# Time mix: the key norm at full width, with its sums by one product with a matrix of ones

## What was changed

The sums of both heads come from one product of a 128 x 128 matrix of ones per head (`head_ones`) with the squares, so that each of the 128 x 512 results already holds its head's sum. The maximum, the root, the inverse and the Newton step then run on 128 x 512 instead of 128 x 8, in two tiles that stand in for small ones (`RK` and `KKN`), and `key_spread` and its eight products go. The factor -0.5 of the Newton step is folded into a copy of `k_k`, so `key_r3` goes as well. In the scan, VectorE's operations are distributed anew over the places between the state steps.

```diff
--- before.py
+++ after.py
@@ -257,10 +257,10 @@
 
 LEVELS = range(1, 6)
 DENSE = ["k", "w", "a", "r", "v", "g"]
-SIDE = ["key_sum", "key_spread", "bonus"]
+SIDE = ["key_sum", "bonus"]
 TURNED = ["V", "B", "K"]
 EARLY_ACT = ["k", "key_square", "w", "a", "blend", "decayed", "grown", "key_root", "r", "v", "g"]
-EARLY_DVE = ["sigmoid", "summed", "k2", "key_max", "key_inverse", "key_r0", "key_r1", "key_r2", "key_r3", "k_grown", "key_unit",
+EARLY_DVE = ["sigmoid", "summed", "k2", "key_max", "key_inverse", "key_r0", "key_r1", "key_r2", "key_unit", "k_grown",
              "b", "b_grown", "a_decayed", "rk", "r_decayed"]
 LAST = LEVELS[-1]
 LEVEL_PE = ["gram0", "gram1", "first", "turned", "rhs"] + [f"{w}{lv}" for lv in LEVELS for w in "AB"]
@@ -331,7 +331,7 @@
         small = SM0 + 2 * CH
         self.last = at(small, NC)
         self.tanh_spare = at(small + 40, 1)
-        self.key_root, self.key_var, self.y_root, self.y_var = (at(small + 8 + i * 8, 8) for i in range(4))
+        self.y_root, self.y_var = (at(small + 8 + i * 8, 8) for i in range(2))
         self.ident, self.ones = k.const(CR_AT, "ident"), k.const(CR_AT, "ones")
         self.eye, self.centre = k.const(CR_AT, "eye"), k.const(CR_AT, "centre")
 
@@ -462,6 +462,7 @@
         dve.tensor_scalar(k.der(0, 8), k.vec("w0", 0, 8), 0.5, None, ALU.mult)
         dve.tensor_scalar(k.der(8, 8), k.vec("a0", 0, 8), 0.5, None, ALU.mult)
         dve.tensor_scalar(k.der(16, 8), k.vec("k_a", 0, 8), -0.5, 1.0, ALU.mult, ALU.add)
+        dve.tensor_scalar(k.der(32, 8), k.vec("k_k", 0, 8), -0.5, None, ALU.mult)
         dve.tensor_scalar(k.der(24, 8), k.vec("k_a", 0, 8), 0.5, None, ALU.mult)
 
     def gate_vector(self, dve):
@@ -557,11 +558,8 @@
 
     def key_sum_tensor(self, pe, n):
         pe.wait_ge(self.early_act.sem, self.early_act.at(n, "key_square"))
-        self.side_pe.done(self.token_sums(pe, 3, self.t["SQ"]), "key_sum")
-
-    def key_spread_tensor(self, pe, n):
-        pe.wait_ge(self.early_dve.sem, self.early_dve.at(n, "key_r3"))
-        self.side_pe.done(self.token_spread(pe, 3, self.key_root), "key_spread")
+        self.side_pe.done(pe.matmul(self.k.ps[:, 3, :], self.k.const(CR_AT, "head_ones"), self.t["SQ"], start=True, stop=True),
+                          "key_sum")
 
     def bonus_tensor(self, pe, n):
         pe.wait_ge(self.early_dve.sem, self.early_dve.at(n, "rk"))
@@ -797,9 +795,7 @@
         self.dense_tensor(pe, 0, 10, 13)
         pe.wait_ge(self.masks_loaded, 16)
         self.key_sum_tensor(pe, 0)
-        self.dense_tensor(pe, 0, 13, 25)
-        self.key_spread_tensor(pe, 0)
-        self.dense_tensor(pe, 0, 25, 27)
+        self.dense_tensor(pe, 0, 13, 27)
         in_level = [(1, 0), (1, 1), (2, 1), (3, 0), (3, 1), (4, 0), (4, 1), (5, 0)]
         for n in range(PAIRS):
             more = n + 1 < PAIRS
@@ -823,8 +819,6 @@
                     self.dense_tensor(pe, n + 1, 12 + i, 13 + i)
                     if i == 1:
                         self.key_sum_tensor(pe, n + 1)
-                    if i == 4:
-                        self.key_spread_tensor(pe, n + 1)
                 last_fill(1)
 
             self.opening_tensor(pe, n)
@@ -877,7 +871,8 @@
                 ins = act.activation(t["INV"], t["CS"], ACT.Exp, scale=0.5 * EXP_HALF)
             elif name == "key_root":
                 since(V, n, "key_max")
-                ins = act.activation(self.key_root, self.key_var, ACT.Sqrt)
+                since(S, n - 1, "bonus")
+                ins = act.activation(t["RK"], t["KKN"], ACT.Sqrt)
             elif name == "r":
                 since(V, n - 1, "r_decayed")
                 ins = act.activation(t["R"], ps[:, 4, :], ACT.Copy)
@@ -994,7 +989,7 @@
 
         k, ps, t, A, V, S = self.k, self.k.ps, self.t, self.early_act, self.early_dve, self.side_pe
         by_chunk, ar = self.by_chunk, self.ar[n % 2]
-        r, v = self.key_root, self.key_var
+        r, v = t["RK"], t["KKN"]
 
         def own(name):
             dve.wait_ge(V.sem, V.at(n, name))
@@ -1019,7 +1014,7 @@
                 ins = dve.tensor_tensor(t["K2"], t["K"], t["BL"], ALU.mult)
             elif name == "key_max":
                 since(S, n, "key_sum")
-                ins = dve.tensor_scalar(v, ps[:, 3, 0:8], 1e-24, None, ALU.max)
+                ins = dve.tensor_scalar(v, ps[:, 3, :], 1e-24, None, ALU.max)
             elif name == "key_inverse":
                 ready("key_root")
                 ins = dve.reciprocal(r, r)
@@ -1032,17 +1027,14 @@
             elif name == "key_r2":
                 own("key_r1")
                 ins = dve.scalar_tensor_tensor(v, v, 3.0, r, ALU.subtract, ALU.mult)
-            elif name == "key_r3":
-                own("key_r2")
-                ins = dve.tensor_scalar(r, v, -0.5, None, ALU.mult)
             elif name == "k_grown":
                 ready("grown")
                 own("k2")
                 since(self.turned_pe, n - 1, "K")
                 ins = dve.tensor_tensor(t["KC"], t["K2"], t["INV"], ALU.mult)
             elif name == "key_unit":
-                since(S, n, "key_spread")
-                ins = dve.scalar_tensor_tensor(t["KKN"], t["K"], k.vec("k_k", n), ps[:, 3, :], ALU.mult, ALU.mult)
+                own("key_r2")
+                ins = dve.scalar_tensor_tensor(v, t["K"], k.der(n + 32), v, ALU.mult, ALU.mult)
             elif name == "b":
                 own("key_unit")
                 ins = dve.scalar_tensor_tensor(t["BN"], t["TA"], 1.0, t["KKN"], ALU.add, ALU.mult)
@@ -1175,8 +1167,8 @@
         self.start_vector(dve, small)
         self.gate_vector(dve)
         self.early_vector(dve, 0, EARLY_DVE)
-        in_scan = {0: ["summed"], 1: ["k2"], 2: ["key_max"], 3: ["key_inverse", "key_r0", "key_r1", "key_r2", "key_r3"],
-                   4: ["k_grown"], 5: ["key_unit", "b"], 6: ["b_grown"], 7: ["a_decayed", "rk"], 8: ["r_decayed"]}
+        in_scan = {0: ["summed"], 1: ["k2"], 2: ["key_max"], 3: ["key_inverse", "key_r0"], 4: ["key_r1", "key_r2"],
+                   5: ["key_unit", "k_grown"], 6: ["b", "b_grown"], 7: ["a_decayed", "rk"], 8: ["r_decayed"]}
         in_levels = {(1, 0): ["y_var", "y_inverse", "y_r0"], (1, 1): ["y_r1", "y_r2", "y_r3"], (2, 1): ["normed"],
                      (3, 0): ["biased"], (3, 1): ["gated"]}
         for n in range(PAIRS):
```

## The program it belongs to

```python
def rwkv7_time_mix(x, mu, w_rkv, ..., k_k, k_a, r_k, gn_g, gn_b, w_o):
    ...
    k = xk @ w_rkv[1]
    ...
    kk = heads(k * k_k)
    kk = kk * lax.rsqrt(jnp.maximum(jnp.sum(kk * kk, axis=-1, keepdims=True), 1e-24))
    k = k * (1 + (a - 1) * k_a)
    ...
    vec_a, vec_b = -kk, kk * a_h

    def step(S, inp):
        r_t, d_t, k_t, v_t, a_t, b_t = inp
        sa = jnp.einsum('bhij,bhj->bhi', S, a_t)
        S = (S * d_t[:, :, None, :] + sa[..., None] * b_t[:, :, None, :]
             + v_t[..., None] * k_t[:, :, None, :])
        return S, jnp.einsum('bhij,bhj->bhi', S, r_t)
    ...
```

## The kernel as it stood

| | before |
|---|---|
| time, median of 3 runs | 2243.07 us (2242.32 to 2243.24) |
| the profiled execution's own time | 2239.94 us |
| its span | 2238.1 us |
| TensorE (PE) busy | 2189.2 us, 98% |
| VectorE (DVE) busy | 1138.2 us, 51% |
| ScalarE (ACT) busy | 740.3 us, 33% |
| PE's share of the chain that ended last | 95% |
| granted TensorE clock, mean | 0.991 |

### One profiled run, no edit

One profiled execution on the slowest core, in us unless ns is written; L12 is line 12 of the kernel. 1 busy time (PEld: TensorE's weight loads), 2 busy tenths in 40 slices (PEclk: granted clock), 3 DMA queues, 4 the chain that ended last, 5 costly groups with the idle time before them and its releaser, 6 DMA issues.

```text
span 2238.1 us, 37706 instructions
## 1 busy us (share of the span) xinstructions
PE 2189.2 (98%) x14864; PEld 1496.0 (67%) x14864; DVE 1138.2 (51%) x2651; ACT 740.3 (33%) x1664; POOL 5.3 (0%) x13
## 2 busy tenths in 40 slices
PE   7999999999999999999999999999999999999997
PEld 3555555548688888855586888888646556544556
DVE  7455455534766652444247666514471666322554
ACT  2444444423323310245332333102210453214551
POOL 0000000000000000000000000000000000000000
PEclk9999999999999999999999999999999999999998
DMA  3100001012222232111212222321431111221112
GB/s 117 60 34 34 34 34 41 20 74 92 89 81 94 78 119 102 40 38 40 74 57 94 76 93 93 114 104 38 103 85 66 48 38 57 75 76 38 38 39 76
DMA packets 23216, 151.24 MB, mean 68 GB/s; under 512 B 2624, under 2 KB 2752, under 8 KB 9248
## 3 DMA queue, kind: packets, MB, share of 16 engines
q1 hardware_dynamic: 22032, 145.56, 18.2%
q0 software_dynamic: 1040, 3.64, 1.1%
HBM read 146.60 MB, written 2.59 MB: 67 GB/s over the span
## 4 chain that ended last, share of the span: by engine, by line
PE 95%; DVE 3%; ACT 1%; issue 1%; DMA 0%; DVEq 0%; SPq 0%; ACTq 0%
PE banks L2026 19%; PE banks L1474 12%; PE banks L1346 8%; PE banks L2516 5%; PE banks L1393 4%; PE banks L2368 3%; PE banks L2726 3%; PE banks L521 3%; PE banks L498 3%; PE banks L531 3%; PE banks L1996 2%; PE banks L1316 2%; PE banks L2402 2%; PE banks L633 2%; PE banks L1282 2%; PE banks L2380 2%
## 5 line engine op out<-in xcount | busy, mean ns | idle before, releaser
L2026 PE MATMUL banks<-arena 128*128 128x256 f32 x2016 | 436.4, 379 | 0.0
L2026 PEld LDWEIGHTS banks<-arena 128*128 128x128 f32 x2016 | 381.8, 189 | 55.1 <-issue 1.0
L1474 PE MATMUL banks<-arena 128*128 128x256 f32 x1232 | 267.7, 378 | 0.1
L1474 PEld LDWEIGHTS banks<-arena 128*128 128x128 f32 x1232 | 232.2, 189 | 33.9 <-issue 0.4
L1346 PE MATMUL banks<-arena 128*128 128x512 f32 x384 | 169.1, 598 | 0.0
L2081 ACT ACTIVATE arena<-banks 128x256 f32<-128x256 f32 x180 | 69.3, 385 | 298.0 <-PE banks L2026 298.0
L2241 DVE SCALAR_TENSOR_TENSOR arena<-arena 128x511 f32<-128x511 f32 (+1 forms) x144 | 108.2, 751 | 74.6 <-ACT arena L2090 57.4
L2437 ACT ACTIVATE arena<-arena 128x128 f32<-128x128 f32 (+3 forms) x192 | 101.5, 530 | 127.4 <-DVE arena L2469 127.2
L2469 DVE CUSTOM_DVE_ANT_0 arena<-banks,arena 128x256 f32<-128x256 f32 (+3 forms) x160 | 70.9, 472 | 134.8 <-PE banks L2368 134.4
L1346 PEld LDWEIGHTS banks<-arena 128*128 128x128 f32 x384 | 72.2, 191 | 92.4 <-issue 90.3
L2516 PE MATMUL banks<-arena 128*128 128x512 f32 x256 | 126.4, 622 | 3.0 <-DVE arena L1944 3.0
(11 more groups left out here) (342 smaller groups left out, 3337.8 us busy)
## 6 DMA issues: line engine op xcount, KB each, us to landing
arena<-up SPq DMA_DIRECT2D x44, 1024.0 KB, 4.8
arena<-down SPq DMA_DIRECT2D x16, 1408.0 KB, 6.2
arena<-w_mix SPq DMA_DIRECT2D x8, 1728.0 KB, 7.0
arena<-e_in SPq DMA_DIRECT2D x12, 1024.0 KB, 5.0
arena<-o_in SPq DMA_DIRECT2D x8, 1024.0 KB, 4.8
arena<-w_o SPq DMA_DIRECT2D x4, 1024.0 KB, 5.7
arena<-q SPq DMA_DIRECT2D x8, 512.0 KB, 3.4
arena<-o_attn SPq DMA_DIRECT2D x4, 1024.0 KB, 4.7
```

Of the source, the lines that this page charges most:

```text
L1474: ins = pe.matmul(ps[:, bank, LO], w[:, t, :], x[:, t, :], start=first and t == 0, stop=t == last, skip_group_check=not first)
L2026: ins = pe.matmul(out, w[:, q, :], x[:, q, :], start=start and q == 0, stop=q == 3, skip_group_check=not start)
```

## Forecast, written ahead of the run

The prediction took TensorE to set the pace where the change acts, with VectorE's queue delaying its state step. Seven pairs lose 7.5 us and the first regains 2.5 us: +5 us, 2248 us, range 2244 to 2253.

## On the chip

The edit hardly moved the run time (+0.31%).

| | before | after |
|---|---|---|
| median | 2242.32 us (13 runs, 2235.93 to 2244.51) | 2247.44 us (13 runs, 2244.63 to 2252.26) |
| the profiled execution's own time | 2239.94 us | 2252.26 us |
| its span | 2238.1 us | 2250.5 us |
| PE busy, DVE busy | 2189.2, 1138.2 us | 2190.9, 1176.7 us |
| granted TensorE clock, mean | 0.991 | 0.987 |

The ratio after to before is 1.0031, 95% interval 1.0022 to 1.0040: slower by 0.3%, 5 us. The profiled execution after is the longest of its 13, so its span shows the mechanism larger than the median does.

A forecast was written before the change was run, and what follows sets the result against it.

The forecast's parts named there:

- A reciprocal costs 6.25 ns a column, 3.3 us for 512: VectorE's key norm, widened from 8 to 512 columns: the reciprocal, behind the first state step, was estimated at 3.3 us.
- One product for the sums costs about what the four small ones cost: On TensorE, the single product for the key norm's sums should cost about the same as the four small products.
- TensorE idles 2 us and loses 1.1 us a pair against before, after the 1.0 us of the spread: In scans preparing a pair, TensorE waits for VectorE's late second state step; seven pairs lose 7.5 us.
- The other wide operations cost nothing: On VectorE, the later Newton operations of the norm fit beside two projections and add no time.
- The first pair gains 2.5 us: First pair: no spread, 1.0 us, and no 1.46 us wait for VectorE before the bonus product.
- Sum +5 us, 2248 us: Whole kernel: seven pairs lose 7.5 us, the first gains 2.5 us; slower had chance 0.52.
- The other side: If the wide reciprocal streams like the 0.68 us product, state steps are never late: 2233.5 us; faster had chance 0.07.

The follow-up runs named there:

- after, once more: The changed kernel, unaltered, measured again beside the follow-up kernels: 2248.34 us (9 runs), ratio 1.0034 to the kernel before.

## Looking back

### Why the prediction was right

**The main cause.** The change is slower because its 128 x 512 reciprocal takes 3.34 us on VectorE and stands in the queue between two state steps. TensorE then waits 1.96 us in each of the seven scans that prepare a pair, which eats the 1.0 us that the dropped spread gives and about as much again. With the reciprocal cut into two parts on either side of the state step, all work of the change kept and VectorE's later operations one place further back, the kernel takes 2223.77 us, where the kernel before beside it takes 2241.23 us; with the whole reciprocal it takes 2247.44 us, against 2242.32 us. One reciprocal of that width added to the kernel before, alone, makes 2247.83 us of 2241.37 us.

**What the prediction said, point by point.**

- *A reciprocal costs 6.25 ns a column, 3.3 us for 512.* It took 3.34 us. The estimate came from reciprocals of 2 and 16 columns, 155 and 243 ns, elsewhere in the trace. The Trainium skill ("VectorE: DVE Perf Modes", "First, the fixed hardware budget") says that the reciprocal is an iterated divide with a repeat count of 8. The trace agrees that it is dearer than a plain product: 3.34 us against 0.69 us on 512 columns. At the 0.96 GHz of the Trainium skill ("VectorE: DVE Perf Modes", "Specifications"), 6.25 ns are 6 cycles a column, an estimate.
- *One product for the sums costs about what the four small ones cost.* In the first pair it took 1.02 us, the four 0.95 us.
- *TensorE idles 2 us and loses 1.1 us a pair against before, after the 1.0 us of the spread.* It waited 1.96 us in each of the seven scans. Where the clock stayed up, the period from one pair's reciprocal to the next one's was 52.35 us against 51.26 us before: 1.1 us lost.
- *The other wide operations cost nothing.* TensorE has no other wait for VectorE in the scans, and none at all with the reciprocal cut and all else as wide.
- *The first pair gains 2.5 us.* From the projections ahead of the norm to the bonus product it took 18.64 us before (54.50 to 73.14) and 15.88 us after (53.45 to 69.33): 2.8 us, the spread and the wait for VectorE.
- *Sum +5 us, 2248 us.* Measured 2247.44 us against 2242.32 us, +5.1 us.

**What the sum left out.** Behind the 1.96 us waits the granted clock of TensorE fell from 1.00 to 0.50 for some 3.5 us. The sum has no term for this. Each fall cost about 1.7 us, in six of seven scans of one profiled execution and in four of seven of another. With two spare products in the place of the wait the clock stayed at 1.00 in every scan, and the kernel took 2241.54 us against 2248.34 us for the changed kernel beside it. That is only 0.2 us above the kernel before, 2241.37 us, where the sum, which knows no falls, has +5 us. In the profiles of these two kernels the time mix is 4.5 us longer, as in the sum, and the rest 2.5 us shorter. So the mechanism and each pair's loss were right, but that the total came out at +5.1 us is in part luck: it holds falls that the sum left out, and the rest of the execution must have been shorter by about as much, which the medians do not place.

In the first profiled execution, up to the last pair's gated product, the two traces differ by 12.2 us: about 7.6 us (seven times 1.08) and 11.1 us by which the six scans with a fall were longer still (the falls, and 0.8 us of waits for issue), less 5.0 us up to the second pair's reciprocal, and less 1.4 us by which one period before was itself too long. Of the 5.0 us the change accounts for 2.8; 1.0 is an earlier start, and some 1.2 lie behind the bonus product, where TensorE waits 1.5 us for issue before and 0.4 us after.

How many falls a median execution has can't be seen, for only profiled executions show their stretches. The mean granted clock of every execution is known, though: of the 13 after, the two at 0.990 took 2245.00 and 2245.31 us, the three at 0.987 2250.76 to 2252.26 us. One fall, 3.5 us at half clock, is worth 0.0008 of that mean by estimate, so the difference is about four falls, if all of it is such falls.

**The other side.** The prediction put the kernel at 2233.5 us if a wide reciprocal streamed, that is, took no longer than a plain product of its width. With a 0.68 us product in its place it took 2224.97 us, and with the reciprocal cut 2223.77 us. By the traces the time mix gave about the 9.5 us that this forecast holds: the last pair's `gated` product, VectorE's last operation of the time mix, began 10.6 and 11.8 us earlier than before. The rest came later, in code that none of the kernels changes:

| | gated product of the last pair at, us | from there to the end, us |
|---|---|---|
| before | 487.6 | 1750.5 |
| after | 499.8 | 1750.7 |
| after, once more | 497.0 | 1750.9 |
| a wide reciprocal added to before | 493.9 | 1751.5 |
| after, wait filled | 492.1 | 1748.0 |
| after, product for the reciprocal | 477.0 | 1744.4 |
| after, reciprocal cut | 475.8 | 1744.5 |

Before has stretches at 0.50 near 1590 and 1850 us that the last two lack. That they lack them is seen; why they come or stay away was not tried and stays open. They need not belong to the change: of 23 executions of the kernel before, the three shortest, at a mean clock of 0.993 and 0.994, took 2234.39 to 2235.25 us. The kernel with the product for the reciprocal, in its one execution at 0.994, took 2223.20 us beside them: 11 to 12 us less, near the 10.6 us of the time mix alone.

### What to carry to other kernels

Before an operation is widened on an engine that is half idle, ask what stands behind it in that engine's queue: one operation of 3.34 us between two steps of a serial chain cost more than the 1.0 us of TensorE work that was saved for each pair, and the same work in two parts left no wait. Estimate an operation's cost by its slope over two sizes in the trace, not by another operation of the same shape. See whether the granted clock falls behind a wait of TensorE, for the wait then costs more than its length: those of 1.96 us cost 1.7 us more in ten of fourteen scans, those of 1.04 us none in seven. Two spare products in the wait kept the clock up here.

### What the runs showed of the hardware

- A reciprocal of float32 on VectorE took 155 ns for 2 columns, 243 ns for 16, 1.89 us for 280 and 3.34 us for 512, where a product of 512 columns took 0.69 us.
- Not expected: the clock of TensorE fell to 0.50 behind waits of 1.96 us, in ten of fourteen scans of the two traces of the changed kernel, and in none of the seven scans with waits of 1.04 us.
- Not expected: the same code behind the time mix took 1744.4 to 1751.5 us in seven traces, with stretches at a granted clock of 0.50 near 1590 and 1850 us in the trace before and none there where the reciprocal was cut.
